# A Hymba-style decoder layer on 8 cores: x ahead of the memory branch, own weights unsplit in column halves, latent values as (P c) W_uv

## What was changed

- Own weights are no longer split. A slot holds two chunks of 128 rows; for each the 64 tokens are stationary in f32, the weights move in f32 straight from the place where they landed, 512 columns into PSUM rows 0 to 63 and the next 512 into rows 64 to 127. Packs (`x_pack`, `y_pack`, `f_pack`, `hid_pack`) and their split stages go. Gate and up share a slot. The fold is 4 transposes.
- The projections of x (slots `xs`) and of mem (slots `m`) run with the contraction outermost: one slot holds two chunks of rows for all columns, and seven (six) accumulations stay open in PSUM. These slots and `uk` are still split, with `HL = 2`; `w_lo` overwrites the landed weights. x and mem come in pairs of chunks through rings of 3 and 4 pairs.
- x and the own queries come first, then `uk`, window attention, MLA, and the memory branch last, with `o` slots (output projection) between.
- MLA values: instead of c W_uv for all tokens, `mix` computes P c (after `turn_c` turns the latent), and `uv` multiplies by W_uv in f32. Key norms of MLA and memory scale the scores. Sums of squares move from POOL to DVE; POOL copies x for the residual in place of a DMA of `x_own`.
- Places: 9 base places, 7 lent early (`LENT_PLACES`), and others when what lies there is done. SP's order is its own list, `LOAD_ORDER`; a place is free when the matmuls of the slot before in it are done.

The diff, cut:

```diff
+    slot.qa.7 rstd.x lift.qa
+    slot.xs.7 x_lo.7 setup.0 lo.xs.7.0 lo.xs.7.1 own.3 angles.0 evac.ckv0 evac.ckv3 evac.va evac.ka evac.ckv1
+        evac.ckv2 c_add.1
+    slot.cm.0 turn_v.0 fold.kr fold.qa c_sq.0 sq.k_a.0 lift.kr c_sq.1 c_sq.2 sq.q_a.0 c_sq.3 hi.uk.0.0
+    slot.cm.1
+    slot.cm.2 evac.kr take.q_a c_add.2 evac.va_T c_add.3 sum.ckv.0
+    slot.cm.3 apply.ckv sum.q_a.0
+    slot.cm.4
+    slot.cm.5 rstd.ckv sines.0 rstd.q_a c_hi.0 c_hi.1 copy_c.0 hi.uk.0.1 lift.cm rstd.k_a copy_c.1 c_hi.2 turn_c.0
+    slot.cm.6 lo.uk.0.1 apply.q_a lo.uk.0.0 take.c_q apply.k_a
+    slot.cm.7 sum.k_a.0 turn_c.1 fold.cm c_lo.0 turn_c.2 turn_c.3 scores.0 sum.k_r.0 c_lo.1 c_lo.2 c_lo.3
+    slot.uk.0 soft.0 evac.uk0 take.q_m tree.c_q.0 evac.uk1 evac.uk2 p_norm.0 c_hi.3 sq.c_q.0 copy_c.2 sq.k_r.0
+        cosine.0 apply.c_q apply.k_r evac.uk3 soft.1 sum.c_q.0 turn.0 rstd.k_r copy_c.3 exp.0 rstd.c_q copy_turned.0
+        sq.q_m.0 scores.1 swap.0 rope.0 p_norm.1 take.q_r take.q_n apply.q_n apply.q_r rope.1 sq.k_n0.0 exp.1
+        mem_hi.0 sq.k_n0.1 rstd.q_m lift.uq values.0
+    slot.uq.0 sum.q_m.0
+    slot.uq.1 turn.1 fold.uq sum.k_n0.1 copy_turned.1 values.1 rstd.k_n0 sq.q_n.0 sum.q_n.0
+    slot.o0.0 y.0 sq.q_r.0 rstd.q_n sq.k_n1.0 sum.q_r.0
+    slot.o0.1 swap.1
+    slot.o0.2 sum.k_n1.1 scores.2 mem_lo.0 soft.2 rstd.q_r sq.k_n1.1 mem_hi.1 m_sq.0 hi.m.1.0 rstd.k_n1 m_sq.1 exp.2
+        scores.3
+    slot.o1.0
+    slot.o0.3
+    slot.o1.1 exp.3 hi.m.0.0 mem_hi.2 copy_turned.2
+    slot.o1.2 turn.2
+    slot.o1.3 turn.3 mix.0 mem_hi.3 copy_turned.3 mem_hi.4 keep_mix.0 keep_mix.1
+    slot.uv.0 soft.3 m_add.1 p_norm.2 mem_lo.1 lo.m.0.0 apply.q_m p_norm.3 lo.m.0.1 lo.m.1.0 mem_lo.2 mem_lo.3
+        hi.m.0.1
+    slot.m.0 m_sq.2 hi.m.1.1 mem_hi.5 mem_hi.6 hi.m.2.0 m_sq.3 mem_lo.4 lo.m.1.1 m_add.2 mem_lo.5 m_add.3 mem_lo.6
+        lo.m.2.0
+    slot.m.1
+    slot.m.2
+    slot.o1.4 lo.m.2.1 m_add.4 mem_lo.7 lo.m.3.0 lo.m.3.1 m_sq.4 hi.m.2.1 y.1 mem_hi.7 hi.m.3.0 m_sq.5 mem_hi.8
+        hi.m.3.1
+    slot.m.3
+    slot.o1.5
+    slot.o0.4
+    slot.o0.5 lo.m.4.0 m_add.5 mem_lo.8 lo.m.4.1 m_add.6 mem_lo.9 lo.m.5.0 mem_lo.10 hi.m.5.0 hi.m.4.0 hi.m.4.1
+        mem_hi.9 mem_hi.10 mem_hi.11 hi.m.5.1 mem_lo.11
+    slot.m.4 mem_hi.12 m_sq.6 mem_hi.13 mem_lo.12 lo.m.5.1 m_sq.7 mem_hi.14
+    slot.m.5 m_add.7 mem_lo.13 m_add.8 mem_lo.14 lo.m.6.0 lo.m.6.1 lo.m.7.1 mem_lo.15 lo.m.7.0 evac.mk0 evac.mk1
+        evac.mk2 evac.mk3 evac.mv0 evac.mv1 hi.m.6.1 hi.m.6.0 hi.m.7.1 rstd.mem mem_hi.15 sum.mem.0
+    slot.m.6 hi.m.7.0
+    slot.m.7 sq.k_m.0 sq.k_m.1 scores.4 sum.k_m.0 scores.5 rstd.k_m sum.k_m.1 soft.4 p_norm.4 soft.5 exp.4 p_norm.5
+        turn.4 copy_turned.4 exp.5 copy_turned.5 values.4 turn.5 values.5 y.2
+    slot.o1.6
+    slot.o0.6 lift.o0 h.0
+    slot.o1.7
+    slot.o0.7 fold.o0
+    slot.gu0.0 lift.o1 sq.h.0
+    slot.gu0.1 h.1 h.2 h.3 sq.h.1 tree.h.0 rstd.h
+    slot.gu0.2 fold.o1 sum.h.1
+"""
 
 
 def make_slots():
 
...
+LOAD_ORDER = """
+    gains first.0 piece.0 piece.1 first.1 piece.2 piece.3 xs.1 x.1 x.2 xs.2 xs.6 smalls xs.3 x.3 qa.2 qa.0 xs.4
+    qa.1 x.4 x.5 xs.5 qa.5 xs.7 qa.4 qa.3 x.6 x.7 uk.0 cm.0 qa.7 o0.2 qa.6 o0.0 cm.3 cm.1 cm.2 cm.7 cm.4 uq.1 o1.0
+    cm.5 cm.6 m.4 m.2 o1.2 o1.1 o1.3 mem.0 mem.2 uq.0 uv.0 causal o0.4 mem.1 o0.3 mem.3 o0.1 m.0 m.1 m.6 o1.5 o1.4
+    m.7 o0.5 m.3 o1.6 mem.4 o0.6 mem.5 o1.7 o0.7 m.5 mem.6 gu0.0 gu0.1 mem.7
+"""
...
+N_BASE = 9
+
+(OWN_PLACE, SWA_PLACE, X_PLACE, C_PLACES, HI_PLACES, MEM_PLACE, KN_PLACE, CT_PLACE, KR_PLACE, PT_PLACE, Y_PLACE) = (
+    11, 12, 13, (14, 15), (16, 17), 18, 19, 20, 21, 22, 23)
+
+LENT_PLACES = {"ang": 24, "win": 25, "k_r": 26, "ckv": 27, "k_n": 9, "c_turned": 10, "k_m": 28}
+LENT_SLOT = {"ang": ("cm", 4), "win": ("uk", 0), "k_r": ("cm", 4), "ckv": ("cm", 2), "k_n": ("cm", 7), "c_turned": ("qa", 6), "k_m": ("m", 6)}
...
+    free_after = {r: -1 for r in list(range(N_BASE)) + list(LENT_PLACES.values())}
+    free_after.update({SWA_PLACE: after_stage("values.1"), KN_PLACE: after_stage("scores.3"),
+                       KR_PLACE: after_stage("scores.3"), CT_PLACE: after_stage("mix.0"),
+                       MEM_PLACE: after_stage("values.5"), PT_PLACE: after_stage("values.5"),
+                       Y_PLACE: max(AT["o0", 7], AT["o1", 7])})
+    free_after.update({r: LAST_C for r in C_PLACES})
+    free_after.update({r: LAST_MEM for r in HI_PLACES + (OWN_PLACE, X_PLACE)})
+    until = {LENT_PLACES[n]: LENT_UNTIL[n] for n in LENT_PLACES}
...
+        place[i], before[i] = r, last.get(r)
+        last[r] = free_after[r] = i
...
             def load_slot(i):
+                r = PLACE[i]
                 if BEFORE[i] is not None:
-                    sp.wait_ge(lo_done, SPLITS[BEFORE[i]])
-                elif PLACE[i] in MEM_PLACES:
-                    sp.wait_ge(slot_done, AT["mv", MEM_PLACES.index(PLACE[i])] + 1)
-                elif PLACE[i] in LATENT_PLACES:
-                    sp.wait_ge(slot_done, AT["uv", 0] + 1)
-                elif PLACE[i] in SUMS_PLACES:
-                    sp.wait_ge(rstd_done, RSTD_AT["mem"])
-                elif PLACE[i] in OUT_PLACES:
-                    sp.wait_ge(slot_done, AT["outb3", 3] + 1)
-                elif PLACE[i] in SWA_PLACES:
+                    sp.wait_ge(slot_done, BEFORE[i] + 1)
+                elif r in HI_PLACES + (OWN_PLACE, X_PLACE):
+                    sp.wait_ge(slot_done, LAST_MEM + 1)
+                elif r == SWA_PLACE:
                     sp.wait_ge(values_done, 2)
-                elif PLACE[i] in MLA_PLACES:
+                elif r in C_PLACES:
+                    sp.wait_ge(slot_done, LAST_C + 1)
+                elif r in (MEM_PLACE, PT_PLACE):
                     sp.wait_ge(values_done, 4)
-                elif PLACE[i] in ATT_PLACES:
-                    sp.wait_ge(values_done, 6)
-                if i in PIECES and i:
+                elif r == KN_PLACE:
+                    sp.wait_ge(scores_done, 4)
+                    sp.wait_ge(sq_done, max(SQ_AT[f"k_n{p}", 1] for p in range(2)))
+                elif r == CT_PLACE:
+                    sp.wait_ge(mix_done, 1)
+                elif r == KR_PLACE:
+                    sp.wait_ge(scores_done, 4)
+                elif r == Y_PLACE:
+                    sp.wait_ge(slot_done, max(AT["o0", 7], AT["o1", 7]) + 1)
+                if i in PIECES:
                     for j in range(PIECES[i]):
                         load_piece(i, j)
                 else:
...
+                elif kind == "mem":
+                    sp.wait_ge(slot_done, (LAST_X if i < MN else AT["m", i - MN]) + 1)
+                    sp.dma_start(mem_raw[:, mem_at(2 * i):mem_at(2 * i) + 2], dram["memT"][i]).then_inc(mem_in[i], 16)
...
+                if name == "m":
+
...
+                    for k, g in rounds:
+                        c = 2 * part + k
...
+                        o = k * 2 * BLK + (int(g[2]) * P if g[:2] == "mk" else BLK)
+                        out = bank[BANK[g]]
+                        if g[:2] == "mk":
+                            a = FIRST.get(g, 0)
+                            last = three(out[:, a:a + MEM], hi[:, o:o + P], lo[:, o:o + P], m_hi, m_lo,
+                                         False, c == KC - 1 and a > 0)
+                        else:
+                            rows = slice(int(g[2]) * P, (int(g[2]) + 1) * P)
+                            wh, wl = hi[:, o:o + BLK], lo[:, o:o + BLK]
+                            mm(out[:], m_hi[:, rows], wh, start=c == 0, stop=False)
+                            mm(out[:], m_hi[:, rows], wl, start=False, stop=False)
+                            last = mm(out[:], m_lo[:, rows], wh, start=False, stop=c == KC - 1)
...
+                elif name == "xs":
+
...
+                        x_hi, x_lo = xg_hi[:, x_at(c)], xg_lo[:, x_at(c)]
+                        o = parts_of(i).index(g) * P
+                        wh, wl = hi[:, k * XH + o:k * XH + o + P], lo[:, k * XW + o:k * XW + o + P]
+                        if g == "kr":
+                            mm(bank[BANK[g]][:], wh, x_hi, start=c == 0, stop=False)
+                            last = mm(bank[BANK[g]][:], wh, x_lo, start=False, stop=c == KC - 1)
+                        else:
+                            a, n = FIRST.get(g, 0), WIN if g in ("ka", "va") else S
+                            start, stop = (False, c == KC - 1 and g == "va") if n < S else (c == 0, c == KC - 1)
+                            last = three(bank[BANK[g]][:, a:a + n], wh, wl, x_hi[:, 0:n], x_lo[:, 0:n],
+                                         start, stop)
...
                 elif name == "uv":
-                    for t, g in enumerate(parts_of(i)):
-                        open_group(g)
-                        out, rows = bank[BANK[g]][:], slice(t * P, (t + 1) * P)
-                        for c in range(BC):
-                            wh, wl = hi[:, c * BLK:(c + 1) * BLK], lo[:, c * BLK:(c + 1) * BLK]
```

(65 more changed lines are left out.)

1220 lines of the change are left out of this document (603 added, 617 removed), and 3 rows, old and new, of the table BANK.

## The program it belongs to

```python
D_MODEL, SEQ, MEM_LEN = 2048, 512, 256
def reference(x, mem, positions, ...):
    hn = rms_norm(h, attn_norm_g)
    q_a, k_a, v_a, c_q, c_kv, k_r, q_m = split(hn @ w_in)
    y_a = swa_sink_attention(rms_norm(q_a), rms_norm(k_a), v_a, positions, sinks)   # 16 heads of 64, window 128
    q_b  = rms_norm(c_q) @ w_uq                        # 4 heads of 128 (nope) + 64 (rope)
    kv_b = rms_norm(c_kv) @ w_ukv                      # keys 128, values 128 per head
    y_b = mla_causal_attention(norm(q_nope), rope(norm(q_rope)), norm(k_nope), rope(norm(k_r)), v_b)
    kv_m = rms_norm(mem) @ w_mem_kv                    # 256 memory places
    y_m = memory_cross_attention(norm(q_m), norm(k_m), v_m)     # 4 heads of 128
    h = h + concat([y_a, y_b, y_m]) @ w_out
    fn = rms_norm(h, ffn_norm_g)
    return h + (silu(fn @ w_gate) * (fn @ w_up)) @ w_down       # d_ff = 5632
```

## Where the time went without the edit

| | us |
|---|---|
| three runs | 701.61, 706.45, 722.23 |
| median | 706.45 |
| the profiled execution: span of the slowest core | 692.0 |
| spans of the 8 cores | 685.7 to 692.0 |
| busy in it: PE, DVE, ACT, POOL | 559.4, 535.6, 447.7, 41.8 |
| DMA | 199.41 MB, mean 288 GB/s |

### Its profile

One profiled execution on the slowest core, in us unless ns is written; L12 is line 12 of the kernel. 1 busy time (PEld: TensorE's weight loads), 2 busy tenths in 40 slices (PEclk: granted clock), 3 DMA queues, 4 the chain that ended last, 5 costly groups with the idle time before them and its releaser, 6 DMA issues.

```text
span 692.0 us, 8181 instructions; the slowest of 8 cores (685.7 to 692.0 us)
## 1 busy us (share of the span) xinstructions
PE 559.4 (81%) x2560; PEld 423.6 (61%) x2560; DVE 535.6 (77%) x415; ACT 447.7 (65%) x409; POOL 41.8 (6%) x39
## 2 busy tenths in 40 slices
PE   2698999993999999998889867677777676767677
PEld 1576787872879668776666645455555454545455
DVE  3975867789857566879999878877787877776776
ACT  5924666753656545878888766766676666666565
POOL 3540000027000000000000000000000000000000
PEclk9999999997999999999999999999999999999999
DMA  8937468781469847999999999999999999999994
GB/s 206 311 117 256 162 233 260 272 291 61 183 227 301 292 183 256 323 339 346 344 346 330 339 341 346 343 329 342 342 344 340 332 338 339 341 343 333 327 325 143
DMA packets 31433, 199.41 MB, mean 288 GB/s; under 512 B 4160, under 2 KB 4416, under 8 KB 8736
## 3 DMA queue, kind: packets, MB, share of 16 engines
q1 hardware_dynamic: 31248, 198.50, 84.8%
q0 software_dynamic: 144, 0.39, 0.1%
HBM read 198.35 MB, written 0.52 MB: 287 GB/s over the span
## 4 chain that ended last, share of the span: by engine, by line
DMA 46%; PE 25%; DVE 13%; ACT 7%; issue 6%; SPq 1%; ACTq 0%; DVEq 0%
DMA raw<-w_down 19%; DVE w_lo L1160 11%; DMA raw<-w_gate 10%; DMA raw<-w_up 9%; ACT w_hi L904 6%; PE bank L679 4%; PE bank L680 4%; DMA raw<-w_own 3%; DMA x_sb<-xT 2%; PE bank L589 2%; PE bank L590 2%; PE bank L591 2%; DMA mem_raw<-memT 2%; PE bank L709 1%; PE bank L749 1%
## 5 line engine op out<-in xcount | busy, mean ns | idle before, releaser
L1160 DVE TENSOR_TENSOR w_lo<-raw,w_hi 128x2048 fp32r<-128x2048 f32 (+1 forms) x197 | 426.6, 2180 | 108.2 <-ACT w_hi L904 107.4
L904 ACT ACTIVATE w_hi<-raw 128x2048 fp32r<-128x2048 f32 (+2 forms) x198 | 349.1, 1774 | 181.1 <-DMA raw<-w_down 42.3
L679 PE MATMUL bank<-w_hi,f_pack 128*128 128x512 f32 x352 | 145.4, 413 | 52.3 <-DVE w_lo L1160 50.8
L680 PE MATMUL bank<-w_lo,f_pack 128*128 128x512 f32 x352 | 138.8, 394 | 0.0
L679 PEld LDWEIGHTS bank<-w_hi,f_pack 128*128 128x128 f32 x352 | 66.5, 189 | 89.0 <-issue 77.2
L679 PE MATMUL bank<-w_hi,hid_pack 128*128 128x512 f32 x176 | 73.2, 416 | 40.0 <-DVE w_lo L1160 40.0
L680 PEld LDWEIGHTS bank<-w_lo,f_pack 128*128 128x128 f32 x352 | 66.6, 189 | 11.5
L679 PEld LDWEIGHTS bank<-w_hi,hid_pack 128*128 128x128 f32 x176 | 33.4, 190 | 61.5 <-issue 55.6
L680 PE MATMUL bank<-w_lo,hid_pack 128*128 128x512 f32 x176 | 69.6, 396 | 0.0
L589 PE MATMUL bank<-xg_hi,w_hi 128*128 128x512 f32 (+1 forms) x96 | 37.8, 394 | 22.3 <-DVE xg_lo L1164 14.6
L749 PEld LDWEIGHTS bank<-stacked,lifted 128*128 128x128 f32 x316 | 40.6, 191 | 6.5 <-issue 4.1
(11 more groups left out here) (208 smaller groups left out, 654.2 us busy)
## 6 DMA issues: line engine op xcount, KB each, us to landing
...
```

Source lines behind the costliest of these rows:

```text
L679: mm(out, x[:, c], hi[:, k * width:(k + 1) * width], start=c == parts[0] * BC, stop=False)
L680: last = mm(out, x[:, c], lo[:, k * width:(k + 1) * width], start=False, stop=c == (parts[-1] + 1) * BC - 1)
L904: A.activation(dst, src, ACT.Copy).then_inc(hi_done, 1)
L1160: V.tensor_tensor(lo, src, hi.bitcast(F32), ALU.subtract).then_inc(lo_done, 1)
```

## Forecast, written ahead of the run

Weight transfer bounds the second half, whatever keeps transfers from starting the first. Stream end 611 plus tail 5 gives 616; hand-overs of 4 make span 620; 14.45 carried over gives 634.5 us, range 614 to 672.

## Measured

New time over old: 0.926, so faster.

The changed kernel took 654.87 us (median of six runs, 650.97 to 666.11) where the kernel before took 703.14 in the same set. The ratio, 0.926 (interval 0.9215 to 0.931), compares only the quicker runs of both sides, because in some runs of either kernel a die of four cores is granted a lower clock and the time is longer. The forecast was 634.5 us with a range of 614 to 672, so direction and range held and the likeliest value was 20 us too low. The profiled execution took 654.06 us; its slowest core is core 1. In these six runs the cores' mean granted clock was 0.80 to 0.94. In the two later sets in which the unaltered kernel ran again it was 0.97 to 0.99, save for two cores in each of two runs (0.93 to 0.94), and there it took 640.5 and 636.5 us (ratios 0.9146, 0.9057 to 0.9236, and 0.916, 0.9122 to 0.9198).

A forecast was written before the change was run, and what follows sets the result against it.

The forecast's parts named there:

- What bounds it: Whole kernel before: second half bound by weight transfer at 340 GB/s, first half by whatever keeps transfers from starting.
- The cross-check: Stream at 300 us: 92 MB instead of 69.9, 65 us ahead; with 12 of tail less 4 of hand-overs, span 619.
- Part 1: Own weights unsplit: both PSUM halves run side by side, 1.7 us a slot, under the 3.08 a slot takes to arrive.
- Part 2: x first, contraction outermost: xs.7 ends near 93 us, the stream is the bound up to cm.6, uk ends at 127.
- Part 3: SP's added waits: uq.0 from 123 to 127 us, window values about free, mem.4 until m.0 ends at 186; stream stands 12.
- Part 4: From 192 us every load finds its place; feed-forward part starts near 255, the stream ends at 611 us.
- The tail: Behind the end of the stream: one pair of passes, lift, fold, two results and out, 5 us.
- it only moves the waits: Rival: the front takes as long as now and only the 12 us tail goes, 694 us; chance 0.06.
- The 14.45 us carried over: The earlier kernel's gap between profiled span 692.0 and median run time, added to span 620 to give 634.5 us.
- The longer front: Rival: small steps in attention and memory prologue end m.0 35 to 50 us later, 669 to 684 us; chance 0.22.
- halves in sequence: Rival: an own slot's two PSUM halves run one behind the other, 3.4 us a slot, PE bound, 781 us; chance 0.06.
- The clock rival: Rival: PE rests in every feed-forward slot and its clock falls to 1.2 GHz throughout, 727 us; chance 0.04.

The follow-up runs named there:

- first execution: The profiled execution of the changed kernel, unaltered, in its first set: 654.06 us, with a granted clock of 0.81 in the front.
- second repetition: The changed kernel, run again unaltered in the second of two later sets: 636.5 us, ratio 0.916 to the kernel before.
- e2: Against the changed kernel, only the load order differs: mem.4 goes behind o0.6, o1.7, o0.7 and m.5; 636.4 us, ratio 0.9145 to the kernel before.

## Afterwards

### Why the prediction came out as it did, step by step

**What bounds it: held.** The second part runs at 0.340 MB/us in both kernels, and the time was won ahead of it. The cross-check was too high: by 300 us not 92 MB had come but 82 in the first execution and 87 on the slowest core of the second repetition.

**Part 1: held at full clock.** Six own slots, in order of time, at 0.81 (first execution, core 1):

```profile
58.58 12.83 PE L766 MATMUL bank<-raw,x_own 128*64 128x512 f32 x48
```

and at 1.00 (second repetition, core 0):

```profile
54.52 10.83 PE L766 MATMUL bank<-raw,x_own 128*64 128x512 f32 x48
```

2.14 and 1.8 us a slot for the 1.7 forecast. The rule of the Trainium skill that I had weighed (TensorE: Matmul & The Clock Gate, "The mechanism") gave an estimated 2.3; a slot at full clock does not bear it out. The 2.14 is no evidence for it either: at that clock fp32r matmuls slowed too (389 to 432 ns each).

**Part 2: held at full clock, missed in the first execution.** xs.7 ended at 94 and 104 us (93 forecast). That the stream alone bounds the front up to cm.6 did not come out: the run with one product fewer waits there for a slot (5.2 us) and for splits (4.6 and 3.3), so TensorE, splits and stream are due together.

**Part 3: two waits missed.** The window values were indeed about free (no wait above 6 us). uq.0 waited 17.8 us for uk instead of 4. m.0 started at 201 and 191 instead of 180. On the slowest core of the second repetition, core 0, TensorE first waits 3.4 us for o0.1 to land, which I had not looked for. Behind this wait it ran at a granted clock of 0.50 (154 to 158 us), which is 1.2 GHz, and the output slot took nearly twice its time; uv later took half as long again (0.57 from 186 to 194 us). Core 7 of the same execution waits 1.0 us, kept 1.00 from 20 to 237 us and started m.0 at 183.5. Core 0, then core 7:

```profile
153.96 3.68 PE L766 MATMUL bank<-raw,y_sb 128*64 128x512 f32 x8 [3.39 <-DMA raw<-w_out]
...
185.27 5.76 PE L738 MATMUL bank<-mixed,raw 128*128 128x64 f32 x32 [1.43 <-ACT mixed L1142]
```

```profile
150.91 1.94 PE L766 MATMUL bank<-raw,y_sb 128*64 128x512 f32 x8 [1.04 <-DMA raw<-w_out]
...
179.65 3.76 PE L738 MATMUL bank<-mixed,raw 128*128 128x64 f32 x32 [1.43 <-ACT mixed L1142]
```

With the swap of o0.1 and o0.4 both the wait and the slow slot are gone. A memory slot takes the 5.6 us forecast at full clock.

**Part 4: the step that failed.** "From 192 us with 55.4 MB in, every load finds its place", and the memory tail "is hidden with 16 us to spare". I looked only at the wait of gu2.6 for gu0.0's place. Seven loads ahead of it take places that the memory values or the last output slots free (gu1.7 waits 9.6 us in L561), and these end with the front. So it is not m.0 that sets the end but the start of the feed-forward part: mem.4's wait, which I had counted one for one, is worth nothing (e2), and the last matmul ends 357 to 362 us behind the start on the slowest core of every execution with all of these places and the output slots in this order. With my start of 255 that is a span of 617 to 621 with the tail, about what I gave; the start was 273 at full clock and 286 at 0.81. My sign, 320 GB/s or more from about slice 11 on, came only from slice 17 on (slices 12, 13 and 16: 81, 239 and 279).

Of the 31 us by which the start was late, 13 lie between the first execution and the second repetition (286.4 and 273.1, slowest cores) and go with the clock. Another 10 lie between that core and core 7 of the same execution (262.7): the late o0.1 and the stretches at or near half the clock. The last 8 are what I undercounted, as core 7 shows: m.0 ends 3.5 us late, the rest of the memory stage takes 1 more, the memory softmax 12.9 us from m.7's last matmul to the values instead of 12, and the four last output slots 8.9 us instead of 6.8, which follow the idle softmax (granted clock 0.54 from 265 to 280 in the first execution).

**The tail: nearly held.** The last of the stream trickles in at 646.3 us, the last matmul ends at 647.9, the span at 652.5: 6.2 us for the 5 forecast.

```profile
647.96 0.60 ACT L1091 ACTIVATE lifted<-bank 128x512 f32<-128x512 f32 x1 [68.51 <-PE bank L766]
```

The 17 us that I read behind the last landing of the kernel before were wrong: its stream still moved 325 GB/s from 675 to 680 us and 118 from 680 to 685, so its tail was some 9 us, and the 12 us of the cross-check and of "it only moves the waits" would have been some 4.

**The 14.45 us carried over: wrong.** The profiled execution took 654.06 us with a span of 652.5: 1.6 lie around it. The span forecast of 620 was 32 us short, and the carry-over hid 13 of that. That the later executions took 640.5 and 636.5, close to the 634.5, is luck for the same reason: there the span was 638.4 and 635.0.

**The rivals.** The longer front came nearest: m.0 ended 21 us late in the first execution, not 35 to 50, mostly by TensorE working densely at 0.81. But its condition, the low clock of the attention chain, came too, for some us at a time: 0.57 from 145 to 153 us there, and the stretches at 0.50 and 0.57 above. "It only moves the waits" and "halves in sequence" did not come. The clock rival fell: with rests of 26 to 37% in each 100 us it was 0.95 to 0.98 from 400 us on, and it was the stretch without rests, 300 to 400, that had 0.81. Nor did that clock cost anything in this part: with mem.4 behind, core 6 had 0.81 from 300 to 400 us and core 2 had 0.98, and their last feed-forward matmuls start 356.9 and 358.2 us behind the first.
